# A hybrid decoder block on eight cores: TensorE waits for its own result in the middle of each accumulation of the projections

### Which function is being tuned?

```python
def token_mixer(h, positions, w_in, w_up_sb, w_up_sa, w_out):
    proj = h @ w_in
    (q_sb, k_sb, v_sb, q_sa, k_sa, v_sa, q_ix, k_ix, w_ix, gate_sb, gate_sa) = jnp.split(proj, cuts, axis=-1)
    o_sb = stick_breaking_attention(heads(q_sb, 8), heads(k_sb, 8), heads(v_sb, 8))
    ...
    o_sa = dsa_attention(q_sa, k_sa, heads(v_sa, 2), q_ix, k_ix, w_ix)
    merged = jax.nn.sigmoid(gate_sb) * (o_sb @ w_up_sb) + jax.nn.sigmoid(gate_sa) * (o_sa @ w_up_sa)
    return merged @ w_out

h = rmsnorm(x, g_pre_mix) * (1.0 + scale1) + shift1
x = x + gate1 * rmsnorm(token_mixer(h, ...), g_post_mix)
h = rmsnorm(x, g_pre_ffn) * (1.0 + scale2) + shift2
x = x + gate2 * rmsnorm(peer_ffn(h, ...), g_post_ffn)   # 128 expert rows gathered for each token
```

### What does the change do?

At the fourth of eight matmuls of an accumulation a semaphore is raised by that matmul's end, and TensorE waits for it before it goes on to the fifth. This is done in `own` (queries and gates), `sb_keys`, the small keys and the values. The three semaphores that told ScalarE and the chunk loads of the query products become one that counts to three.

```diff
-        for first, n, name in ((C_QIX, 1, "qix_done"), (C_QSB, 1, "qsb_done"), (C_QSA, 1, "qsa_done"),
-                               (C_GATE, 3, "gate_done"), (C_OUT, 1, "out_first_done")):
+        for first, n, name in ((C_QIX, 3, "own_done"), (C_GATE, 3, "gate_done"), (C_OUT, 1, "out_first_done")):
...
+            paused = [0]
+
+            def pause(ins):
+
+                paused[0] += 1
+                ins.then_inc(sem("paced"), 1)
+                pe.wait_ge(sem("paced"), paused[0])
...
                     last = pe.matmul(bank(dst_bank), h_own(k), w[:, k, :], start=(k == 0), stop=(k == KC - 1))
+                    if k == KC // 2 - 1:
+                        pause(last)
...
-            own(C_QIX, 3, "qix_done")
-            own(C_QSB, 4, "qsb_done")
-            own(C_QSA, 5, "qsa_done")
+            own(C_QIX, 3, "own_done")
+            own(C_QSB, 4, "own_done")
+            own(C_QSA, 5, "own_done")
...
                         last = pe.matmul(bank(KSB_BANK[j] + half), w[:, k, j * P:(j + 1) * P],
                                          hT[:, k, half * HALF:(half + 1) * HALF], start=(k == 0), stop=(k == KC - 1))
+                        if k == KC // 2 - 1:
+                            pause(last)
...
                     last = pe.matmul(ps[:, SMALL_BANK[t % 3], 0:SMALL], hT[:, k, t * P:(t + 1) * P], w_s[:, k, :],
                                      start=(k == 0), stop=(k == KC - 1))
+                    if k == KC // 2 - 1:
+                        pause(last)
...
                     last = pe.matmul(bank(4 + t % 4), hT[:, k, t * P:(t + 1) * P], w[:, k, :], start=(k == 0), stop=(k == KC - 1))
+                    if k == KC // 2 - 1:
+                        pause(last)
...
-            act.wait_ge(sem("qix_done"), 1)
+            act.wait_ge(sem("own_done"), 1)
...
-            act.wait_ge(sem("qsb_done"), 1)
+            act.wait_ge(sem("own_done"), 2)
...
-            act.wait_ge(sem("qsa_done"), 1)
+            act.wait_ge(sem("own_done"), 3)
```

### What did one profiled run look like?

How to read it: one execution, slowest core, us unless ns; L and a number is a source line. 1 busy time by engine, 2 the same in 40 slices (tenths; PEclk the granted TensorE clock), 3 DMA queues, 4 the chain that set the end, 5 groups by cost and what they waited for, 6 DMA issues and landing times.

```text
span 807.8 us, 6496 instructions; the slowest of 8 cores (804.0 to 807.8 us)
## 1 busy us (share of the span) xinstructions
PE 650.2 (80%) x2196; PEld 328.9 (41%) x2196; DVE 506.0 (63%) x1069; ACT 173.6 (21%) x399; POOL 176.1 (22%) x167
## 2 busy tenths in 40 slices
PE   3899998999999999999769677686773966649665
PEld 3845664444444467644733242332421322213221
DVE  6625755999997354323676584865848657585444
ACT  1336513201003156702120020200202011010002
POOL 0100000000000112100425425153242543415410
PEclk9579999999899999999978989899898897989999
DMA  8999365305913450069499999999999999999993
GB/s 254 329 340 332 132 221 196 104 15 193 324 67 120 132 192 2 20 201 315 155 335 344 340 337 323 341 339 344 338 339 331 340 345 328 340 340 342 337 336 146
DMA packets 28691, 206.09 MB, mean 255 GB/s; under 512 B 3697, under 2 KB 3697, under 8 KB 7153
## 3 DMA queue, kind: packets, MB, share of 16 engines
q0 software_dynamic: 21312, 153.63, 55.8%
q1 hardware_dynamic: 7344, 52.04, 19.8%
q10 hardware_dynamic: 2, 0.02, 0.0%
HBM read 205.14 MB, written 0.52 MB: 255 GB/s over the span
## 4 chain that ended last, share of the span: by engine, by line
PE 52%; DMA 28%; DVE 12%; issue 4%; ACT 2%; POOL 1%; SPq 1%; DVEq 0%; ACTq 0%; POOLq 0%
DMA kv_room<-in_experts,eid 12%; PE ps L713 12%; DMA h_room<-in_experts,eid 11%; PE ps L524 7%; PE ps L417 7%; PE ps L388 7%; PE ps L441 3%; DMA ada_room<-in_experts,eid 3%; DMA ring<-in_w_ada_cols 3%; PE ps L643 2%; PE ps L620 2%; PE ps L532 1%; PE ps L505 1%; PE ps L535 1%; PE ps L581 1%
## 5 line engine op out<-in xcount | busy, mean ns | idle before, releaser
L713 PE MATMUL ps<-kv_room,h_room 128*128 128x512 f32 x232 | 114.6, 628 | 45.3 <-DVE h_room L1289 45.3
L713 PE MATMUL ps<-h_room 128*128 128x512 f32 x192 | 102.6, 676 | 58.3 <-DVE h_room L1289 58.2
L1296 DVE CUSTOM_DVE_ANT_0 kv_room<-kv_room,later 128x1024 f32<-128x1024 f32 x58 | 71.0, 1224 | 61.0 <-DMA kv_room<-in_experts,eid 60.9
L946 ACT ACTIVATE h_room<-h_room 128x1 f32<-128x1 f32 x128 | 26.0, 203 | 306.5 <-DVE h_room L1296 306.5
L1296 DVE CUSTOM_DVE_ANT_0 h_room<-h_room,later 128x1024 f32<-128x1024 f32 x48 | 58.7, 1224 | 51.3 <-DMA h_room<-in_experts,eid 51.2
L713 PEld LDWEIGHTS ps<-kv_room,h_room 128*128 128x128 f32 x232 | 43.2, 198 | 114.2 <-DVE h_room L1289 72.7
L1356 POOL DMA_INDIRECT h_room<-in_experts,eid x48 | 55.3, 1152 | 156.3 <-PE ps L713 101.7
L1356 POOL DMA_INDIRECT kv_room<-in_experts,eid x58 | 70.4, 1214 | 84.4 <-PE ps L713 80.3
L713 PEld LDWEIGHTS ps<-h_room 128*128 128x128 f32 x192 | 38.6, 214 | 119.0 <-DVE h_room L1289 81.8
L524 PE MATMUL ps<-ring,h_room 128*128 128x512 f32 x128 | 60.1, 634 | 0.0
L417 PE MATMUL ps<-h_room,ring 128*128 128x512 f32 x128 | 59.4, 628 | 0.8 <-ACT kv_room L795 0.8
(11 more groups left out here) (212 smaller groups left out, 817.2 us busy)
## 6 DMA issues: line engine op xcount, KB each, us to landing
ada_room<-in_w_ada_rest POOLq DMA_DIRECT2D x16, 1024.0 KB, 6.5
ring<-in_w_gate SPq DMA_DIRECT2D x4, 2048.0 KB, 11.4
ring<-in_w_ada_cols SPq DMA_DIRECT2D x3, 2048.0 KB, 17.1
ring<-in_w_query SPq DMA_DIRECT2D x3, 2048.0 KB, 11.3
h_room<-in_xT SPq DMA_DIRECT2D x16, 256.0 KB, 18.0
ring<-in_w_up SPq DMA_DIRECT2D x2, 2048.0 KB, 11.5
ring<-in_w_out SPq DMA_DIRECT2D x2, 2048.0 KB, 10.3
ring<-in_w_qix SPq DMA_DIRECT2D x2, 1024.0 KB, 24.1
```

The costliest lines, as they stand in the source:

```text
L713: last = pe.matmul(bank(half), diag[j % DIAGS], rows[j % ROWBUFS][:, D + half * HALF:D + (half + 1) * HALF], start=(j == 0), stop=(j == NP ...
L946: act.activation(gelus[:, j:j + 1], dots[:, j:j + 1], ACT.Gelu).then_inc(sem("gelu_done"), 1)
L1296: dve.tensor_tensor_reduce(in_row, in_row, h2, 1.0, 0.0, ALU.mult, ALU.add, dots[:, j:j + 1]).then_inc(sem("dot_done"), 1)
```

### What were the times without the change?

| | |
|---|---|
| time, median of 3 runs | 811.48 us (810.72 to 812.02) |
| the profiled execution's own time | 809.63 us |
| its span (slowest of 8 cores, 804.0 to 807.8 us) | 807.8 us |
| TensorE matmul busy | 650.2 us, 80% |
| VectorE busy | 506.0 us, 63% |
| ScalarE busy | 173.6 us, 21% |
| mean DMA rate | 255 GB/s |
| TensorE's share of the chain that ended last | 52% |
| DMA's share of it | 28% |

### What was expected?

The prediction took TensorE to bound the kernel until about 380 us, with DMA-fed expert rows, untouched, filling the rest. It summed 811.5 + 12 for stops - 6 from the clock = 817.5 us, range 808.5 to 825.

### Faster or slower?

The kernel needs nearly the same time, 0.45% more.

| | before | after |
|---|---|---|
| time, median | 811.13 us (10 runs: eight of 810.48 to 812.02, two of 840.18 and 849.27) | 814.78 us (9 runs, 813.41 to 816.68) |
| ratio, with its 95% interval | | 1.0045 (1.0034 to 1.0056) |
| the profiled execution's own time | 809.63 us | 813.74 us |
| its spans by core | 804.0 to 807.8 us, mean 805.8 | 802.7 to 811.9 us, mean 807.8 |

The change makes the kernel slower by 3.65 us, 0.45%. The cores also drift apart: in 12 executions of the change the mean of the eight spans was 808.0 us, 2.2 us above the one trace of before, but the time is that of the slowest core. In the experiments further down some pairs of neighbouring cores ran at a clock of 0.81 from about 140 to 290 us, with the kernel before as with the others, and ended some 28 us late or more; unless a number is called a time, it is taken from the other cores.

A forecast was written before the change was run, and what follows sets the result against it.

The forecast's parts named there:

- TensorE bound this part: Until about 380 us TensorE bounds the kernel with hardly any idle time; the 31 added stops remove no work.
- priced a stop at 0.42 us, 13.0 us in all: Projections: each wait of TensorE on its own result costs an estimated 0.42 us, 13.0 us for 31.
- two stops absorbed ahead of a wait: First small-key tiles: two stops precede a wait for the squares, TensorE idle 1.4 us anyway; about 12 us stays.
- the lowered clock cost 15 us before: Stretches with stops: TensorE's lowered granted clock, 0.81 at 200 to 220 us, costs an estimated 15 us.
- 6 us of that return: Stretches with stops: a third to a half of the lowered clock's cost, 6 us, returns as TensorE is less busy.
- a stop makes TensorE a tenth less busy: Dense stretches: a 0.42 us stop in every eight products of 0.43 us makes TensorE about a tenth less busy.
- The other side: Dense stretches: lighter load keeps the clock nearly full, returns all 15 us, about 808.5 us; chance of faster 0.2.

### Why was the prediction right in its direction, and which terms were off?

The measured outcome, 814.78 us against 811.13 us, has one main cause: TensorE bounds the projections, and each of the 31 stops holds it up for 0.31 us. The values alone show it: at full clock they took 56.2 us with no stop, 58.7 us with 8 and 61.3 us with 16. The stages ahead of the attention loop, from the first query product on, hold 30 of them and grew by 8.9 us at full clock. In the result less was seen, 4.8 us on the longest core of that part and 3.65 us in the time, because TensorE's granted clock was lowered less than before: it took 11.7 us from the mean core between 45 and 340 us after the change and 19.8 us before it. What raised the clock is open.

- **The prediction had TensorE bound this part, so that the stops add to it: right.** The attention loop, in which TensorE also waits for others, took 68.8 to 69.3 us on every core with and without the stops.
- **It priced a stop at 0.42 us, 13.0 us in all: too high.** It is 0.31 to 0.32 us. The price was put together from the drain of a product, 0.16 us, the release, 0.1 us, and a weight load, 0.19 us; these make 0.45 us and not 0.42 us. The price left out that the two loads after a stop follow each other within 0.30 to 0.34 us in place of 0.43 us or more each, so that part of the delay is made good.
- **It had two stops absorbed ahead of a wait and 12 us left on the path: right in the count, too high in the sum.** Ahead of the attention loop 28 stops of 0.31 to 0.32 us are 8.7 to 9.0 us, and 8.9 us were measured; the one stop in the loop did not show; the small keys grew by 2.0 us for 8 stops, as expected of two absorbed ones. Where the clock was full in the kernel before, the attention loop also became 1.3 us shorter, since TensorE had waited there for VectorE, and 7.6 us were left. I did not see that place; in the result it played no part, as the lowered clock had used up that wait already.
- **It had the lowered clock cost 15 us before: right in size.** The part took 299.2 us in the mean of the cores and 284.5 us on cores of another chip at nearly full clock, 14.7 us less; without the loop the difference is 16 us. The granted clock of the rows adds up to more, 19.8 us on the mean core, so not all of it lengthened the part.
- **It had 6 us of that return: near the mean, too much for the core that counts.** The part grew by 2.2 us in the mean of the cores, so 8.9 - 2.2 = 6.7 us came back; its longest core grew by 4.8 us, so 4.1 us came back there. I had reckoned as if all cores got the same, while two cores even became 1.6 and 2.1 us shorter.
- **It said that a stop makes TensorE a tenth less busy: wrong.** A float32 product is run in two passes of 0.43 us, so an accumulation is 16 passes, 6.9 us, and a stop of 0.31 us is a twentieth.

The predicted 817.5 us thus came out 2.7 us too high from two errors that worked against each other: a cost of 12 us that was 8.9 us (by the price at full clock), and a return of 6 us that was 4.1 us on the longest core. That is 4.8 us net there, 4.1 us in the slowest span and 3.65 us in the median time; the starting point, 811.5 us for 811.13 us, makes the rest. That the total came near is partly luck. The other side, a return of all 15 us and 808.5 us, did not come: the clock was still 0.89 in the mean of 200 to 240 us on the slowest core.

What was shown and what not. That a stop is dear, about 0.3 us, and not the 0.12 us that 3.65 us / 31 would make it, is shown: with 62 stops in the projections the spans grew by 16.8 us. With the 31 stops moved into the attention loop they grew by 15.0 us, of which the clock, at half for a few microseconds, took up to 4.7 us in the mean of the cores. That the kernel with stops lost less to the lowered clock is read from one trace of each kernel. The spans of 12 executions with stops agree: 808.0 us in the mean, 2.2 us above the kernel before, while at full clock the difference was 6.5 to 6.6 us. That idle moments brought this about is not shown. A busy product in place of each stop was meant to tell, but it only ran where the clock stayed at 1.00 in the dense stretches, and there it cost 5.8 to 6.0 us beside the 6.5 to 6.6 us of the stops.

Not explained either is how often a pair of neighbouring cores ended late on the three other chips, in the traces at a clock of 0.81 from about 140 to 290 us, which made an execution some 25 us longer or more. With the change this happened in all 10 executions and the times were 831 to 850 us; with the kernel before it happened in 8 of 22, with a busy product in place of each stop in 12 of 14, with two stops in each accumulation in 5 of 10, with the stops in the attention loop in 4 of 6. Where the result was measured it was not seen with the change, while two of ten times of the kernel before were 840 and 849 us. On the undisturbed cores of the other chips the change made the mean span 6.5 to 6.6 us longer. So it was a loss wherever it ran.

### What carries over to other kernels?

A wait of TensorE on its own result in a dense stretch costs about 0.3 us however short it looks in the idle column; look at the gaps between weight loads to price it. The figure is for float32 products of 512 columns. Such waits did not pay here even where the clock was lowered, and what came back was not shown to be their doing; if you try them, count what the slowest core gets and not the mean. Compare lengths of a stage at the same granted clock: the same kernel took 793, 800 and 811 us at different times and on different chips, which is more than most changes are worth.

### What did the hardware show that I had not expected?

- **The 0.81 clock is not a matter of the program alone.** The kernel before had TensorE busy for 20.00 of 20 us at 200 to 220 us in both of its traces, at 0.81 on the slowest core of the first and at 1.00 on a core of the second, which ran on chip C; whether the chip or its condition at the time makes the difference is not known. The Trainium skill, page "TensorE: Matmul & The Clock Gate", section "Seeing it yourself", tells of a peak-current limit at 13/16 of full clock that takes a whole die. The level agrees with the 0.81 of the rows. The whole die does not: in the result with the stops in, core 0 had 1.00 at 260 to 280 us and core 2, beside it on the same die, had 0.86 (the row below; core 0's stands in the section on the result), and it was neighbouring pairs of cores that had the same pattern. In the first trace with a busy product in place of each stop cores 6 and 7 lost 28 us to it between 110 and 280 us, and cores 4 and 5 of the same die nothing.

```profile
260.00:280.00 20.00, 19.21 (x43) 7.66 (x42) 7.60 (x12) 2.79 (x6) 2.32 (x6) 0.86 0.33 107
```

- **A wait for another engine can be paid again through the clock.** On core 0 of the kernel before, on chip C, TensorE stood still for 3.3 us of six, after which the clock went to half for some 3 us and took another 1.7 us. Five of its eight cores had such a fall after waits for VectorE of 1.9 to 3.7 us, and took 286.4 to 288.8 us for the part; the other three had waited 0.9 to 1.6 us for it, had no fall and took 284.3 to 284.6 us. With the stops ahead of that place neither the wait for VectorE nor the fall was seen on the eight undisturbed cores of two traces.
